# The mLSTM gate panel with its weights' low halves in columns beside the high ones

## What was changed

The low halves of the gate weights are written to columns 64 to 127 of the block of each contraction tile, beside the high halves in columns 0 to 63. One matmul with the high part of the activations and 100 weight columns then gives both high by high (partitions 0 to 35) and low by high (partitions 64 to 99); a second one with 36 columns adds high by low. ScalarE copies the partitions from 64 on, with the scale and the bias, and VectorE adds the partitions from 0 on, scaled, to that copy. The bank counts as free after VectorE's second addition. A new semaphore, `gates_low`, orders VectorE behind ScalarE.

```diff
         def gate_cols(v, part_):
-            return split_of(v, part_)[:, 0:KD * GWD].rearrange("p (k a n) -> p k a n", k=KD, a=2)[:, :, :, 0:HEADS]
+            return split_of(v, 0)[:, 0:KD * P].rearrange("p (k l a n) -> p k l a n", k=KD, l=2, a=2)[
+                :, :, part_, :, 0:HEADS]
...
-            if VISITS[v].role[0] == "gates":
-                w, m = GWD, GATE_ROWS
             if ks[0] == 0:
                 pe.wait_ge(w_ready, v + 1)
                 if prev is not None:
                     drained(pe, prev)
-            for k in ks:
+            if VISITS[v].role[0] == "gates":
+                for k in ks:
+                    for xp, m in ((0, GWD + GATE_ROWS), (1, GATE_ROWS)):
+                        ins = pe.matmul(ps[0:m, bank, 0:GW], split_of(v, 0)[:, k * P:k * P + m], x[:, xp, k0 + k, cols(g)],
+                                        start=(k == 0 and xp == 0), stop=(k == kt - 1 and xp == 1),
+                                        skip_group_check=True)
+            for k in ks if VISITS[v].role[0] != "gates" else ():
...
-                   for v, by in ((GATES, "act"), (QV[0][0], "act"), (QV[0][1], "act"), (QV[0][2], "dve"))]
+                   for v, by in ((GATES, "dve"), (QV[0][0], "act"), (QV[0][1], "act"), (QV[0][2], "dve"))]
...
+        gates_low = sem("gates_low")
...
-                if UNITS[n].by == "act":
+                if UNITS[n].by == "act" or role[0] == "gates":
                     act.wait_ge(unit_done, n + 1)
                 if role[0] == "gates":
-                    act.activation(li[:, cols(g)], ps[0:HEADS, bank, 0:GW], ACT.Identity, scale=1 / WS,
+                    act.activation(li[:, cols(g)], ps[GWD:GWD + HEADS, bank, 0:GW], ACT.Identity, scale=1 / WS,
                                    bias=b_if[:, 0:1])
-                    act.activation(fx[:, cols(g)], ps[32:32 + HEADS, bank, 0:GW], ACT.Identity, scale=1 / WS,
-                                   bias=b_if[:, 1:2]).then_inc(evac["act"], 1)
+                    act.activation(fx[:, cols(g)], ps[GWD + 32:GWD + 32 + HEADS, bank, 0:GW], ACT.Identity, scale=1 / WS,
+                                   bias=b_if[:, 1:2]).then_inc(gates_low, 1)
...
-                if UNITS[n].by == "dve":
+                if VISITS[UNITS[n].visit].role[0] == "gates":
+                    g, bank = UNITS[n].g, UNITS[n].bank
+                    dve.wait_ge(gates_low, g + 1)
+                    dve.scalar_tensor_tensor(li[:, cols(g)], ps[0:HEADS, bank, 0:GW], 1 / WS, li[:, cols(g)],
+                                             ALU.mult, ALU.add)
+                    dve.scalar_tensor_tensor(fx[:, cols(g)], ps[32:32 + HEADS, bank, 0:GW], 1 / WS, fx[:, cols(g)],
+                                             ALU.mult, ALU.add).then_inc(evac["dve"], 1)
+                elif UNITS[n].by == "dve":
```

## The computation

```python
proj = u @ w_in                       # (tokens, 1024) @ (1024, 4*1024 + 8)
q, k, v, o, gates = jnp.split(proj, [D, 2 * D, 3 * D, 4 * D], axis=-1)
gates = gates.astype(jnp.float32) + b_if
log_i = gates[..., :ML_HEADS]
log_f = jax.nn.log_sigmoid(gates[..., ML_HEADS:])
```

## Baseline

| what | value |
|---|---|
| time, median of 3 runs | 2697.01 us (2698.54, 2692.72, 2697.01) |
| span of the profiled execution | 2696.3 us |
| TensorE matmul, busy | 2624.9 us, 97% |
| TensorE weight load, busy | 1876.1 us, 70% |
| VectorE, busy | 1245.7 us, 46% |
| ScalarE, busy | 1026.6 us, 38% |
| GpSimd, busy | 447.6 us, 17% |
| TensorE's share of the chain that ended last | 90% |
| mean granted TensorE clock | 0.991 |

### One profiled run, no edit

How to read it: one execution, slowest core, us unless ns; L and a number is a source line. 1 busy time by engine, 2 the same in 40 slices (tenths; PEclk the granted TensorE clock), 3 DMA queues, 4 the chain that set the end, 5 groups by cost and what they waited for, 6 DMA issues and landing times.

```text
span 2696.3 us, 49457 instructions
## 1 busy us (share of the span) xinstructions
PE 2624.9 (97%) x20217; PEld 1876.1 (70%) x20217; DVE 1245.7 (46%) x2059; ACT 1026.6 (38%) x1896; POOL 447.6 (17%) x512
## 2 busy tenths in 40 slices
PE   8999899999999999999999999999999999999998
PEld 5666666656588768886566766667656886788765
DVE  5555533335744213444754344344477541154454
ACT  4454332224443214333443333324365431244333
POOL 4000023222033002311101020111101220123121
PEclk9999999999999999999999999999999999999999
DMA  7211269771211311125435242322411112011442
GB/s 250 63 40 42 87 220 342 239 251 50 78 64 33 81 53 59 53 76 160 119 89 89 36 118 45 102 62 88 151 52 69 63 57 62 32 64 48 134 130 97
DMA packets 257659, 266.14 MB, mean 99 GB/s; under 512 B 10668, under 2 KB 217810, under 8 KB 256796
## 3 DMA queue, kind: packets, MB, share of 16 engines
q1 hardware_dynamic: 231772, 166.10, 22.0%
q0 software_dynamic: 25088, 94.79, 10.0%
q10 hardware_dynamic: 576, 2.10, 0.2%
HBM read 227.45 MB, written 35.50 MB: 98 GB/s over the span
## 4 chain that ended last, share of the span: by engine, by line
PE 90%; DVE 5%; ACT 2%; issue 1%; DMA 0%; POOL 0%; SPq 0%; DVEq 0%; ACTq 0%; POOLq 0%
PE ps L372 49%; PE ps L1130 25%; PE ps L1941 2%; PE ps L1929 1%; PE ps L1627 1%; PE ps L1980 1%; PE ps L1706 1%; PE ps L2475 1%; PE ps L2455 1%; PE ps L2489 1%; PE ps L2511 1%; DVE arena L883 1%; PE ps L2498 1%; PE ps L1692 1%; DVE hT L887 1%
## 5 line engine op out<-in xcount | busy, mean ns | idle before, releaser
L372 PE MATMUL ps<-u,w_split 128*128 128x352 f16 (+1 forms) x4752 | 753.0, 315 | 9.8 <-DVE u L737 5.9
L372 PEld LDWEIGHTS ps<-u,w_split 128*128 128x128 f16 (+1 forms) x4752 | 462.7, 99 | 260.8 <-issue 20.8
L372 PE MATMUL ps<-arena,w_split 128*128 128x352 f16 x3663 | 560.7, 313 | 3.7 <-DVE w_split L345 1.5
L372 PEld LDWEIGHTS ps<-arena,w_split 128*128 128x128 f16 x3663 | 357.6, 98 | 200.7 <-issue 9.4
L1130 PE MATMUL ps<-hT,w_split 128*128 128x264 f16 x3456 | 400.6, 276 | 3.2 <-ACT arena L1170 3.2
L1130 PEld LDWEIGHTS ps<-hT,w_split 128*128 128x128 f16 x3456 | 337.8, 98 | 54.9 <-issue 2.1
L345 DVE SCALAR_TENSOR_TENSOR w_split<-w_raw,w_split 128x1024 f16<-128x1024 f32 (+2 forms) x133 | 184.5, 1389 | 296.6 <-ACT w_split L329 296.1
L1130 PE MATMUL ps<-u,w_split 128*128 128x264 f16 x2592 | 303.4, 276 | 0.0
L1130 PEld LDWEIGHTS ps<-u,w_split 128*128 128x128 f16 x2592 | 253.6, 98 | 38.3
L329 ACT ACTIVATE w_split<-w_raw 128x1024 f16<-128x1024 f32 (+2 forms) x133 | 155.5, 1171 | 135.7 <-PE ps L372 97.3
L343 DVE SCALAR_TENSOR_TENSOR w_split<-arena,w_split 128x512 f16<-128x512 f32 x126 | 85.9, 724 | 103.9 <-ACT w_split L323 103.9
(11 more groups left out here) (405 smaller groups left out, 2987.1 us busy)
## 6 DMA issues: line engine op xcount, KB each, us to landing
w_raw<-in_w_down SPq DMA_DIRECT2D x58, 704.0 KB, 4.7
w_raw<-in_w_in SPq DMA_DIRECT2D x56, 512.0 KB, 7.7
arena<-in_w_gu SPq DMA_DIRECT2D x18, 1024.0 KB, 5.2
w_raw<-in_w_gu SPq DMA_DIRECT2D x18, 1024.0 KB, 5.2
hT<-in_cache_k SPq DMA_DIRECT2D x64, 256.0 KB, 4.3
hT<-in_cache_k POOLq DMA_DIRECT2D x64, 256.0 KB, 4.6
hT<-in_cache_v SPq DMA_DIRECT2D x64, 256.0 KB, 5.0
hT<-in_cache_v POOLq DMA_DIRECT2D x64, 256.0 KB, 5.5
```

The source lines that it names most:

```text
L372: ins = pe.matmul(ps[0:m, bank, 0:GW], split_of(v, wp)[:, k * w + col * P:k * w + col * P + m], x[:, xp, k0 + k, cols(g)], start=(k == 0 a ...
```

## Measured

The edit hardly moved the run time (+0.13%).

The changed kernel takes 2698.97 us (median of 20 runs, 2694.95 to 2701.47), the kernel before 2695.54 us (median of 20 runs, 2691.98 to 2698.54). The ratio is 1.0013, 95% interval 1.0007 to 1.0019: slower by 3.4 us, and by 1.9 to 5.1 us within the interval. The 24 matmuls are gone, and the time went up.

What follows compares the result with a forecast made beforehand. TensorE was taken to bound the kernel where the change acts; 0.15 us from the first two gate units and 1.25 us from the third made about 1.4 us less: 2695.6 us, between 2691.5 and 2699.0.

Steps and rivals of the forecast that it cites:

- widening a weight block to 100 columns costs nothing and 24 products fall away: Gate units: cost goes with the 352 moving columns; 24 products of 157 ns go, 3.8 us, 1.25 us per token group.
- the seventh unit waits for VectorE's additions: Seventh unit, reusing the first gate unit's bank: starts at about 1384.75 us, before 1384.89 us; 0.15 us gained, not 2.5.
- the third gate unit's 1.25 us is gained whole: Last token group: low halves come at about 1391.4 us, in time; TensorE runs without a break behind, so 1.25 us is kept.
- The way to the other side that was named: VectorE's additions or its wait for ScalarE delay the low halves; third gate unit onward waits some 3 us; about 2699 us.
- the 2.35 us by which the wait of 0.55 us was to grow: Seventh unit's wait for its bank: two shorter gate units bring work forward 2.5 us, but only 0.15 us is gained.

## Review

### Why the prediction was wrong

The main cause: the two gate products of a contraction tile (128 of the 1,024 channels) have weight blocks of 100 and 36 columns in turn, and at each step between them the next weight load is not hidden behind the running matmul. A gate product costs 270 ns where it cost 157 ns, so the 16 of a gate unit (the gates of a third of the tokens) take 4.3 us where 24 had taken 3.7 us. It is shown by the order alone: with the same products sorted by width a gate unit took 2.66 us, and with 100 columns in both it took 2.55 us. Beside it, and of like size, stands a wait: the seventh of the 12 units of work reuses the first gate unit's PSUM bank, which VectorE now frees late, and TensorE stood still for 2.82 us where it had stood for 0.55 us. With the first unit's copies and additions moved ahead the kernel took 2695.74 us, with 100 columns in both products 2695.42 us, and with both 2691.03 us, against 2698.97 us for the change as made and 2695.3 to 2695.5 us for the kernel before. Each of these times is known against the kernel before to about 0.1%, some 2.4 us, so the two costs, 3.5 and 3.2 us, cannot be ranked.

Point by point:

- That widening a weight block to 100 columns costs nothing and 24 products fall away, for 3.8 us gained. This is the step that failed. The first half holds: 48 products with 100 columns took 7.7 us. What was missing is that the second product stayed at 36, so that the widths alternate; 157 ns had been read from a stretch in which all 72 loads had one width, and was carried over to one in which no two neighbours have. The term measured 1.7 us lost, for 3.8 us gained.
- That the seventh unit waits for VectorE's additions, so that most of the first two units' gain is not kept. The wait was right in mechanism and size. The idle time that it implied was 2.9 us, from the end of the sixth unit, 1384.34 us in the trace before, less 2.5 us, to a start at 1384.75 us; it measured 2.82 us, with the two additions 0.51 and 0.52 us long, directly behind the two scalings.
- That a wait of this length can be followed by a lower clock was not priced. The seventh unit's 24 products took 5.42 us at a granted clock of 0.57, for 3.74 us at 1.00: 1.7 us more. It vanished with the wait when the additions were moved ahead. It is not certain to follow: of the five profiled executions with this wait of 2.82 us four show it, and the one with 100 and 68 columns does not (3.74 us).
- That the third gate unit's 1.25 us is gained whole. The alternation reversed it: that unit took 4.3 us like the others.
- The way to the other side that was named, the low halves of the last third's activations held back on VectorE so that the third gate unit waits, was not what happened: they ended at 1392.78 us, and that unit began at 1394.89 us. The time it gave, about 2699 us, came about by other means, and so by luck.

The kernel before held a sign of the step that failed, at the few places where its widths changed:

```profile
1364.15 7.32 PE L372 MATMUL ps<-u,arena 128*128 128x352 f16 x48
...
1371.31 7.43 PE L372 MATMUL ps<-u,w_split 128*128 128x352 f16 x48
...
1374.99 3.40 PEld L372 LDWEIGHTS ps<-u,w_split 128*36 128x36 f16 x24 [0.29 <-issue]
...
1378.67 1.39 PE L786 MATMUL ps<-arena,ones 128*32 128x352 f32 x16
```

The first row is 48 products with 128 columns, and 7.16 us pass from its start to the next product. The second is 24 with 128 columns and then 24 with 36 (a merged row has the name of its first), and 7.36 us pass. The load unit sat idle for 0.29 us ahead of the first load with 36 columns. So the step into 36 columns and the one out of it took about 0.1 us each, as much as each of the 15 steps within a gate unit of the change.

In the forecast's own terms: 3.8 us gained by the units, less the 2.35 us by which the wait of 0.55 us was to grow, made 1.4 us gained. In the wave the units lost 1.7 us, the wait grew by 2.3 us, and the lower clock took 1.7 us more. Without the alternation alone, with 100 columns in both products, the kernel was still 0.1 us slower than before and not 1.4 us faster, which fits the clock's 1.7 us; its interval, 2.2 us faster to 2.4 us slower, does not tell these apart. That 2698.97 us lies just inside the range, up to 2699.0 us, is no support for the forecast: it started from 2697.01 us, the median of three runs, and the median of 20 is 2695.54 us.

The terms read from the one pair of profiles, 1.7 + 2.3 + 1.7 us, exceed the 3.4 us by which the medians differ. That pair gives 1.7 us back at another place where the clock fell before and not after; how often either fall comes in the other runs is open, since only the profiled executions show where the clock fell.

### What to carry to other kernels

A product's price read from a stretch of equal weight loads need not hold where the widths of neighbours differ: here it held with 100 beside 68 columns and with 100 beside 128, and not with 100 beside 64 or 36; two different widths of 64 or fewer were not run. When products of two widths are merged, give both the wide one, or sort them by width, and check the idle time ahead of the weight loads, since TensorE's busy share shows nothing of it. When a copy out of PSUM moves to an engine with an ordered list of other work, look up what stands ahead of it in that list and which later unit wants the bank. A wait on TensorE may cost more than its length, as the products behind it can run at half the clock: here 1.7 us on top of 2.3 us.

### What the runs showed of the hardware

- TensorE pays for a step between weight blocks somewhere between 64 and 68 columns: 100 beside 64 columns took 276 ns a product, 100 beside 68 took 159 ns, all at a granted clock of 1.00, with f16 and 352 moving columns, in one trace each. The load unit's idle time ahead of a load across the step was 0.16 us in nearly all cases.
- Weight loads of 100 columns took 125 ns and those of 128 columns 98 ns in the same stretch. The wider one is the quicker, and both stay hidden behind a product of 154 to 160 ns. The Trainium skill states in "TensorE: Matmul & The Clock Gate", Weight-path perf modes, that a faster way of loading weights is on when their number is 128 and the input type is not fp32; the 98 ns beside 125 ns agree.
- After 2.82 us without a matmul the granted clock fell to half for 3.4 us in four profiled executions of five. In the changed kernel's trace TensorE had been busy without a break for 43 us before the gap.
